# The gate rows spread over the partitions by a TensorE product instead of by DMA through device memory

### What is the reference?

```python
def rmsnorm(x, g):
    x32 = x.astype(jnp.float32)
    y = x32 * lax.rsqrt(jnp.mean(x32 * x32, axis=-1, keepdims=True) + EPS)
    return (y * g.astype(jnp.float32)).astype(x.dtype)

def trunk_layer(l, x, cond, w_ada, b_ada, norm_pre, norm_post, w_in, w_out,
                attn_sink, pool_w, pool_scale, sgu_norm, sgu_w, sgu_b,
                rope, ctx_k, ctx_v):
    ...
    mod = jax.nn.silu(cond) @ w_ada[l] + b_ada[l]
    shift, scale, gate = jnp.split(mod[:, None, :], 3, axis=-1)
    h = rmsnorm(x, norm_pre[l]) * (1 + scale) + shift
    proj = h @ w_in[l]
    ...
    x = x + gate * rmsnorm(o @ w_out[l], norm_post[l])
    return x, k, v

def reference(x_prompt, x_sample, cache_k, cache_v, c, c_ctx, w_ada, b_ada, norm_pre, norm_post,
              w_in, w_out, attn_sink, pool_w, pool_scale, sgu_norm, sgu_w, sgu_b):
    ...
    for l in range(DEPTH):
        ...
        xp, kp, vp = trunk_layer(l, xp, cond_ctx, w_ada, b_ada, norm_pre, norm_post, w_in, w_out,
        ...
        xs, _, _ = trunk_layer(l, xs, c, w_ada, b_ada, norm_pre, norm_post, w_in, w_out,
        ...
```

### What does the change do?

The gate rows no longer go through device memory. When a gate block is finished, VectorE puts it into `gate_parts` in fp32r: the rounded value in the two rows of each group, and by a factor of -1 on the second two the remainder of the rounding. A constant selector, `row_select`, loaded at the start and copied once to fp32r on ScalarE, has ones in the rows of one condition. For each out chunk and condition TensorE multiplies a 32-row slice of the selector with the 32 rows of `gate_parts`, which puts the gate row into all 128 partitions of a side bank, and ScalarE copies the bank to `silu`. These entries now stand at steps 10 and 12 of the out chunks, 7 and 9 in the last of a layer, where the reads stood at 6 and 7; they take part in the turns of the side banks. The two stores and the 16 broadcast reads are gone. The first use of `ident` waits for the three constants together.

```diff
         if kind == "out":
 
             for n in range(2):
-                put(c, 6 + n, "gate_y", c, n)
+                put(c, (7 if c in LAST else 10) + 2 * n, "gate_y", c, n)
             if c not in LAST:
                 for t in range(TOKS):
                     put(nxt, t, "evac", c, t)
...
                 put(L1 + 1, 9 * n // 4, "lane_sum", half, i, j // 2, j % 2)
         put(L1 + 1, 9 * SUM_LOADS * (half + 1) + 2, "fold", half)
     put(10, 5, "cols", SCALE_BLOCK)
-    put(9, 2, "gate_store", 0)
-    put(L1 + 9, 8, "gate_store", 1)
     return at
 
 
 
-SIDE = {"first_ada", "first_cols", "cols", "h", "ada", "turn", "turn_p", "pv", "scores", "o", "dft_ctx", "dft_lat",
+SIDE = {"first_ada", "first_cols", "cols", "h", "gate_y", "ada", "turn", "turn_p", "pv", "scores", "o", "dft_ctx", "dft_lat",
         "dft_ch", "pool", "pool_mix", "mix", "fold", "wide_fold"}
 
 
...
 
 def hybrid_step(nc, x_prompt, x_sample, cond_cols, w_ada, first_cols, ada_rows, norm_rows, w_in, w_out, cache_kt,
                 cache_v, sink_units, pool_w, pool_scale, sgu_norm, sgu_wt, sgu_bt,
-                identity, fold_select, rope, window_mask, dft, pool_mats,
+                identity, row_select, fold_select, minus_lo_rows, rope, window_mask, dft, pool_mats,
                 y_prompt, y_sample, new_k, new_v):
     table = timetable()
     side = [e for p in places() for e in table.get(p, ()) if e[0] in SIDE]
...
         w_hi = tensor("w_hi", [WRING, 2, CW], F32R)
         w_lo = tensor("w_lo", [WRING, 2, CW], F32R)
         ident = tensor("ident", [P])
+        row_sel = tensor("row_sel", [2, P])
         fold_sel = tensor("fold_sel", [2, 32])
+        row_sel_r = tensor("row_sel_r", [2, P], F32R)
+        minus_lo = tensor("minus_lo", [1])
         cond = tensor("cond", [KT, 32])
         cond_in = tensor("cond_in", [KT, 2])
         scale_t = tensor("scale_t", [KT, 2])
...
         lanes = tensor("lanes", [2, LANES], at=place[0])
         rows = tensor("rows", [CW])
         gate = tensor("gate", [CW])
-        spare = tensor("spare", [CW])
+        gate_parts = tensor("gate_parts", [CW], F32R)
         bias_rows = tensor("bias_rows", [CW])
         weight_rows = tensor("weight_rows", [CW])
         silu = tensor("silu", [2, CW])
...
         pool_ctx = pool_m[:, 0:512].rearrange("p (g n) -> p g n", g=4)
         pool_own = pool_m[:, 512:1536].rearrange("p (a g n) -> p a g n", a=2, g=4)
         pool_cross = pool_m[:, 1536:1600].rearrange("p (a g n) -> p a g n", a=2, g=4)
-
-        gate_rows = nc.dram_tensor("gate_rows", (2, N_OUT, 2, CW), F32).ap()
 
         bank = [ctx.enter_context(nc.psum_tensor(f"bank{i}", [P, CW], F32)) for i in range(8)]
 
...
         x_mean = sem("x_mean")
         x_root = sem("x_root")
         x_scale = sem("x_scale")
-        gate_stored = sem("gate_stored")
-        gate_in = [sem("gate_in0"), sem("gate_in1")]
+        rows_selectable = sem("rows_selectable")
         xn_ready = sem("xn_ready")
         xn_act = sem("xn_act")
         ln_var_ready = sem("ln_var_ready")
...
 
             pool.dma_start(ident[:, :], identity).then_inc(const_in, 16)
             pool.dma_start(first_c[:, :, :], first_cols).then_inc(first_in, 16)
+            pool.dma_start(row_sel[:, :, :], row_select).then_inc(const_in, 16)
+            pool.dma_start(minus_lo[:, :], minus_lo_rows).then_inc(const_in, 16)
             pool.dma_start(fold_sel[:, :, :], fold_select).then_inc(fold_in, 16)
 
             wait_full(pool, "first_ada", len(STAGES) - 1, 3)
...
                 elif what == "first_cols":
                     b = e[1]
                     wait_free(pe, "first_ada", b, ENTRIES[b] - 1)
-                    pe.wait_ge(const_in, 16)
+                    pe.wait_ge(const_in, 48)
                     for i in range(ENTRIES[b]):
                         last = pe.transpose(out[:, i * P:(i + 1) * P], (rows, gate)[b % 2][:, i * P:(i + 1) * P],
                                             ident[:, :])
...
                     wait_acc(pe, gate_of(layer, k), TOKS - 1)
                     for t in range(TOKS):
                         last = pe.transpose(out[:, t * P:(t + 1) * P], mixed[:, t, k * P:(k + 1) * P], ident[:, :])
+                elif what == "gate_y":
+                    c, n_cond = e[1:]
+                    layer, _, col = CHUNKS[c]
+                    j = col // CW
+                    pe.wait_ge(rows_done, NORM_BLOCKS.index(GATE_BLOCK[layer]) + 1)
+                    pe.wait_ge(rows_selectable, 1)
+
+                    last = pe.matmul(out[:, :], row_sel_r[32 * j:32 * j + 32, n_cond, :],
+                                     gate_parts[32 * j:32 * j + 32, :], start=True, stop=True)
                 elif what == "turn":
                     c, t = e[1:]
                     if (c, t) in nth_roped:
...
                                               side_bank(e)[:, i * GROUP:(i + 1) * GROUP], ACT.Identity,
                                               bias=sgu_b_sb[:, h:h + 1], scale=1.0)
                     freed(last, e)
-                elif what == "gate_store":
-                    layer = e[1]
-                    m = GATE_BLOCK[layer]
-                    act.wait_ge(rows_done, NORM_BLOCKS.index(m) + 1)
-                    for j in range(N_OUT):
-                        act.dma_start(gate_rows[layer, j], (gate, junk)[layer][32 * j:32 * j + 2, :])\
-                            .then_inc(gate_stored, 16)
                 elif what == "gate_y":
                     c, n_cond = e[1:]
-                    layer, _, col = CHUNKS[c]
                     if n_cond == 0:
 
                         wait_acc(act, c - 1, TOKS - 1)
-                        act.wait_ge(gate_stored, 16 * N_OUT * (layer + 1))
-                    act.dma_start(silu[:, n_cond, :],
-                                  gate_rows[layer, col // CW, n_cond:n_cond + 1, :].partition_broadcast(P))\
-                        .then_inc(gate_in[n_cond], 16)
+                    wait_full(act, *e)
+                    freed(act.activation(silu[:, n_cond, :], side_bank(e)[:, :], ACT.Copy), e)
                 elif what == "first_weights":
                     round_half(e[1])
                 elif what == "xn":
...
             norm_x()
             for j in range(PIECES):
                 norm_piece(0, j)
+            act.wait_ge(const_in, 48)
+            act.activation(row_sel_r[:, :, :], row_sel[:, :, :], ACT.Copy).then_inc(rows_selectable, 1)
             for p in places():
                 ahead = half_ahead(p)
                 if ahead is not None and p[1] < FIRST:
...
                 dve.wait_ge(weight_in, 16 * (NORM_BLOCKS.index(m) + 1))
                 last = dve.scalar_tensor_tensor(out=dst[:, :], in0=dst[:, :], scalar=1.0 if m == SCALE_BLOCK else 0.0,
                                                 in1=weight_rows[:, :], op0=ALU.add, op1=ALU.mult)
+                if m in GATE_BLOCK:
+                    then_own(last)
+                    dve.wait_ge(const_in, 48)
+                    then_own(dve.tensor_copy(gate_parts[:, :], dst[:, :]))
+                    last = dve.scalar_tensor_tensor(out=gate_parts[:, :], in0=gate_parts[:, :].bitcast(F32),
+                                                    scalar=minus_lo[:, 0:1], in1=dst[:, :],
+                                                    op0=ALU.mult, op1=ALU.add)
                 last.then_inc(rows_done, 1)
 
             def norm_x(layer):
...
             def y_mix(c, t):
 
                 n_cond = min(t, 1)
-                dve.wait_ge(gate_in[n_cond], 16 * (nth_out[c] + 1))
+                wait_free(dve, "gate_y", c, n_cond)
                 dve.wait_ge(y_squared, TOKS * nth_out[c] + t + 1)
                 then_own(dve.tensor_reduce(stat[:, 0, t:t + 1], sq[:, t, :], AX.X, ALU.add))
                 dve.tensor_scalar(stat[:, 1, t:t + 1], stat[:, 0, t:t + 1], 1.0 / D, EPS, ALU.mult, ALU.add)\
...
                         dve.wait_ge(bias_in, 16 * (BIAS_ORDER.index(m) + 1))
 
                         wait_full(dve, *{0: ("first_cols", len(STAGES) - 1), 1: ("first_cols", len(STAGES) - 1),
-                                         2: ("cols", SCALE_BLOCK), 3: ("cols", SCALE_BLOCK)}[m])
+                                         2: ("cols", SCALE_BLOCK), 3: ("gate_y", L1 - 1, 1)}[m])
                         freed(dve.tensor_tensor(dst[:, :], side_bank(e)[:, :], bias_rows[:, :], ALU.add), e)
                     else:
 
...
                     if n == 0:
 
                         wait_full(dve, "cols", SHIFT_BLOCK)
+                        wait_full(dve, "gate_y", L1 - 1, 1)
                         wait_free(dve, "ada", GATE_BLOCK[1], 0, SEAM_ADA)
                     if half and i == j == c_ == 0:
                         wait_full(dve, "fold", 0)
...
 
                         dve.wait_ge(y_squared, TOKS * nth_out[c] + t + 1)
                         n_cond = min(t, 1)
-                        dve.wait_ge(gate_in[n_cond], 16 * (nth_out[c] + 1))
```

(11 more changed lines are left out.)

### What does the profiler show before the change?

The page is one execution under the profiler, slowest core; times in us unless marked ns, Lnnn a source line. Parts: engine busy times, 40 slices in busy tenths (PEclk is TensorE's granted clock), DMA queues, the critical chain, the costliest instruction groups (busy, mean ns, idle before and its releaser), DMA issues.

```text
span 1171.9 us, 13814 instructions
## 1 busy us (share of the span) xinstructions
PE 1116.5 (95%) x5388; PEld 874.3 (75%) x5388; DVE 713.5 (61%) x981; ACT 413.4 (35%) x643; POOL 49.8 (4%) x96
## 2 busy tenths in 40 slices
PE   3999999999999999999999699999999999999996
PEld 1555667877877877787787488888878888788885
DVE  3444455687787885578894653566746764353335
ACT  4323234333355342233332772223333323233332
POOL 0000010000000001001111000000000000000000
PEclk9999999999999999999999899999999999999998
DMA  9999984664666477567778343446355556334423
GB/s 313 359 315 283 324 275 151 233 216 155 240 219 239 156 257 287 199 216 234 256 272 310 130 144 117 153 145 217 125 179 180 184 175 214 110 126 162 131 85 107
DMA packets 120112, 240.07 MB, mean 205 GB/s; under 512 B 5696, under 2 KB 42592, under 8 KB 116976
## 3 DMA queue, kind: packets, MB, share of 16 engines
q1 hardware_dynamic: 105776, 190.86, 48.0%
q0 software_dynamic: 11360, 40.95, 10.7%
q10 hardware_dynamic: 2912, 7.39, 1.9%
HBM read 235.47 MB, written 3.70 MB: 204 GB/s over the span
## 4 chain that ended last, share of the span: by engine, by line
PE 76%; DMA 8%; DVE 7%; issue 4%; ACT 3%; SPq 2%; DVEq 0%; ACTq 0%
PE bank L814 22%; PE bank L816 21%; PE bank L815 21%; DMA raw_first<-in_w_ada 4%; DMA wide_raw<-in_w_ada 3%; DVE w_lo L1242 2%; DVE wide L1416 2%; PE bank L931 1%; PE bank L752 1%; SPq L617 1%; ACT silu L1078 1%; DVE x L1292 1%; PE bank L838 1%; PE bank L914 1%; PE bank L976 1%
## 5 line engine op out<-in xcount | busy, mean ns | idle before, releaser
L814 PE MATMUL bank<-w_hi,h_op 128*128 128x512 f32 x1128 | 463.6, 411 | 4.3 <-DVE w_lo L1242 3.9
L816 PE MATMUL bank<-w_hi,h_op 128*128 128x512 f32 x1128 | 442.9, 393 | 0.0
L815 PE MATMUL bank<-w_lo,h_op 128*128 128x512 f32 x1128 | 441.8, 392 | 0.0
L1242 DVE TENSOR_TENSOR w_lo<-raw,w_hi 128x1024 fp32r<-128x1024 f32 x224 | 273.2, 1221 | 171.8 <-ACT w_hi L1013 171.7
L1013 ACT ACTIVATE w_hi<-raw 128x1024 fp32r<-128x1024 f32 x224 | 234.4, 1054 | 277.3 <-PE bank L816 266.2
L814 PEld LDWEIGHTS bank<-w_hi,h_op 128*128 128x128 f32 x1128 | 213.2, 189 | 78.5 <-issue 31.5
L816 PEld LDWEIGHTS bank<-w_hi,h_op 128*128 128x128 f32 x1128 | 212.7, 189 | 47.2
L815 PEld LDWEIGHTS bank<-w_lo,h_op 128*128 128x128 f32 x1128 | 213.6, 189 | 39.9 <-issue 0.7
L1416 DVE SCALAR_TENSOR_TENSOR wide<-wide_raw,cond,wide 128x1024 f32<-128x1024 f32 x120 | 151.9, 1276 | 18.6 <-DMA wide_raw<-in_w_ada 18.6
L814 PE MATMUL bank<-w_hi,o_low 128*128 128x512 f32 x192 | 76.3, 397 | 0.9 <-DVE w_lo L1242 0.8
L816 PE MATMUL bank<-w_hi,o_low 128*128 128x512 f32 x192 | 74.9, 390 | 0.0
(11 more groups left out here) (182 smaller groups left out, 772.7 us busy)
## 6 DMA issues: line engine op xcount, KB each, us to landing
raw<-in_w_in SPq DMA_DIRECT2D x68, 1024.0 KB, 6.2
raw_first<-in_w_ada SPq DMA_DIRECT2D x64, 512.0 KB, 7.9
raw<-in_w_ada SPq DMA_DIRECT2D x32, 1024.0 KB, 5.5
wide_raw<-in_w_ada POOLq DMA_DIRECT2D x64, 512.0 KB, 4.5
raw<-in_w_out SPq DMA_DIRECT2D x32, 1024.0 KB, 5.2
raw<-in_w_in SPq DMA_DIRECT2D x24, 512.0 KB, 6.9
silu<-gate_rows ACTq DMA_DIRECT2D x16, 256.0 KB, 4.4
x<-in_x_sample SPq DMA_DIRECT2D x2, 1024.0 KB, 8.7
```

Source lines behind the costliest of these rows:

```text
L814: pe.matmul(out, operand(layer, kind, 0, k, t), hi, start=k == begin, stop=False)
L815: pe.matmul(out, operand(layer, kind, 0, k, t), lo, start=False, stop=False)
L816: last = pe.matmul(out, operand(layer, kind, 1, k, t), hi, start=False, stop=k == end)
L1242: dve.tensor_tensor(w_lo[:, half % WRING, :, :].rearrange("p k n -> p (k n)"), src, hi, ALU.subtract)\
```

### What were the times without the change?

| | before |
|---|---|
| time, median of 3 runs | 1172.09 us (1172.07 to 1173.76) |
| time of the profiled execution | 1173.76 us |
| its span | 1171.9 us |
| TensorE (PE) busy | 1116.5 us, 95% |
| VectorE (DVE) busy | 713.5 us, 61% |
| ScalarE (ACT) busy | 413.4 us, 35% |
| mean DMA rate | 205 GB/s |

### What did the forecast say?

TensorE was taken to set the pace where the change acts; 3.6 (products) + 1.0 (waiting) + 0.4 (opening) - 0.7 (credit) = +4.3 us gave 1176.4 us, range 1173.6 to 1179.4, slower at 0.75.

### Faster or slower?

Run time went up by 0.96%.

The changed kernel took 1183.72 us (median of 4 runs, 1182.51 to 1185.13) against 1172.59 us before (1172.07 to 1173.76): 11.1 us more. The ratio is 1.0096, 95% interval 1.0083 to 1.011, so it is slower. The profiled execution took 1183.69 us with a span of 1181.6 us, 9.7 us more than the span before. TensorE was busy for 1126.5 us (1116.5 us before), VectorE for 715.6 us and ScalarE for 421.4 us.

The account below looks back on a forecast made before the run.

Parts of the forecast that it names:

- the frame: Out chunks of both layers: TensorE sets the pace, added products are paid for, lighter DMA repays at most 1.8 us.
- the credit: Removing the 16 copies of 256 KB lightens traffic for the wide sums: 0.7 us of the 1.8 us waiting saved.
- 16 selecting products: TensorE, two for each of 8 out chunks: 512 columns at 0.227 us each, 3.6 us added.
- Waiting in the last chunks: Last chunk of each layer: the copy after step 9 delays roundings and split before step 12; 0.5 us twice, 1.0 us.
- The opening: Opening, where DMA engines are full: loading 0.13 MB of selector at 314 GB/s adds 0.4 us.
- The path to "not slower": Out chunks: all 1.8 us of waiting goes, copies fit ScalarE's slack; +1.8 us, 1173.9 us; within 0.2% given 0.2.

Follow-up runs that it names:

- full rows: The changed kernel with the selecting product reading all 128 rows of selector and gate parts instead of 32: 1179.64 us, ratio 1.0062 to the kernel before.
- late loads: The changed kernel with 128-row selecting products, steps 5 and 7 in the last chunks, and both constants loaded behind the opening: 1173.60 us, ratio 1.0016.
- full rows and earlier: The changed kernel with 128-row selecting products and steps 5 and 7 in place of 7 and 9 in the last chunks: 1176.22 us, ratio 1.0034.

### Why was the prediction wrong?

The prediction said slower by 4.3 us, 1176.4 us, at most 1179.4 us. The kernel became slower by 11.1 us, 1183.7 us. The direction and the frame held: TensorE is full where the change acts (all of 120 us from 1020 to 1140 us, before and after), so that work put into its stream is paid for. Two terms of the sum were clearly too small, a third may have been, and the credit was too small as well.

**The main cause: 16 selecting products, put at 3.6 us, cost 9.9 us.** The step that failed took the distance between products of one shape (0.227 us) for a product of another shape. The selecting product uses 32 rows of the array, its neighbours 128. Its start comes 0.32 us after the product before it, the next one 0.41 us later and the one after that 0.34 us later: 0.62 us in all, 0.39 us of it for going into the other shape and back. A chunk with two of them takes 33.97 us where it took 32.64 us, which makes 0.66 us each; so 9.9 us is if anything too low. With a selector and gate parts of all 128 rows, and the rest kept, the distances around the product were 0.23 us, the chunk took 33.11 us and the kernel 1179.64 us, 4.1 us less. With each 32-row product issued twice in a row the second added 0.25 us, and the kernel took 4.9 us more, where 16 further costs of 0.62 us would be 9.9. So neither the semaphore waits nor the new operands and bank of the product cost the time, but the change of shape. The Trainium skill, "TensorEngine Tiling (Array Packing)", section "Tiling Modes", says that changing the tiling mode, and not only the tile, drains TensorE; the distances of 0.32 and 0.41 us in and out, and the 0.25 us that a second product in the same mode added, agree.

The timed 4.1 us is less than the 16 x 0.39 = 6.3 us of the distances. The intervals of the ratios (1.0083 to 1.011 with 32 rows, 1.0041 to 1.0084 with 128) allow both. In the traces 1.3 us of what is missing arose before the first out chunk, where the kernels do the same work and single executions differ by up to 2.7 us; why they do is open.

**Waiting in the last chunks, put at 1.0 us, cost about 2.9 us.** The prediction saw that the second copy to `silu` comes after step 9 and ahead of the two last roundings, and that the last split would be late. It left out the table load of 1.28 us and the square root of 0.20 us, which the timetable puts between these roundings. TensorE sat idle for 1.3 us before step 12 in each layer. With the products at steps 5 and 7 in place of 7 and 9 this wait was gone and the kernel took 1180.86 us, 2.9 us less.

**The opening, put at 0.4 us: what it cost is open, between nothing and 2.6 us.** The bytes of the two new constants were priced and nothing else. But between 8 and 10 us the DMA engines moved 162 to 213 GB/s with the new loads and 426 to 434 GB/s without, while the tokens and the first weights were being fetched. A tile of the tokens landed later (ScalarE started on it at 13.2 in place of 11.3 us), and the first weight product started at 28.4 to 28.8 us in place of 27.0 us. With both constants loaded behind the opening (on top of 128 rows and the earlier steps in the last chunks) the DMA share at 8 to 10 us was 0.96 to 0.98, the first weight product started at 26.9 us and the kernel took 1173.60 us, where it took 1176.22 us with the loads in the opening; by the ratios to the kernel before the difference is 2.1 us (1.0034, 1.0024 to 1.0045, against 1.0016, 1.0007 to 1.0025). That run also moved the making of the selector on ScalarE and the wait for the identity. Two things speak against so much in the changed kernel itself: in its trace the delay is gone by the first out chunk, which it reaches 1.0 us ahead of the kernel before (505.07 against 506.08 us). And the kernel before with only the constant of 4 bytes for each partition loaded in the opening had in its trace the same late first product (28.6 us), but cost nothing measurable (ratio 1.0002, 0.999 to 1.0013). Whether the 128 KB selector costs time alone, or only both together, wasn't tried.

**The credit, put at 0.7 us, was about 2.1 us.** TensorE's waits for splits in ordinary chunks fell from 4.7 to 2.6 us; the 1.8 us between 500 and 645 us went entirely. In all six traces without the 16 broadcast reads these waits are 2.5 to 2.8 us, in both with them 4.7 and 5.7 us. That the reads caused the difference is likely, but no run took them away alone.

Together, without the opening: 9.9 + 2.9 - 2.1 = 10.7 us. In the traces the changed kernel is 1.0 us ahead at the first out chunk and 9.7 us behind at the end, which are the same 10.7 us; timed were 11.1 us. From the runs that take out one thing after another: full rows 4.1, then earlier steps 3.4, then late loads 2.6, and 1.5 us left over the kernel before, 11.6 us in all, because the kernel before took 1172.09 us beside the last of them and 1172.59 us beside the change. The main cause and the second are settled, their sizes to about 2 us. The path to "not slower" that the prediction named, all waits gone and 1.8 us left, came close only with the products at 128 rows, the copies earlier and the loads late: 1173.60 us, still slower by 1.5 us (ratio 1.0016, 1.0007 to 1.0025).

### What carries over to other kernels?

Before a small product is put into a full stream of TensorE, compare its rows and columns with those of its neighbours; here it was cheaper to multiply 128 rows with zeros in 96 of them (0.23 us) than 32 rows (0.62 us). When a copy is put ahead of work with little slack, write down everything that the engine does between there and the deadline from the timetable, table loads too. Constants that are used late are better loaded behind an opening that DMA bounds: here moving two of them out was part of a step that took 2.6 us off, though 0.5 KB alone cost nothing measurable.

### What was not expected of the hardware?

- A product of 32 rows between products of 128 rows, all with 512 columns of fp32r: starts 0.32, 0.41 and 0.34 us apart in place of 0.227 us. A second one of 32 rows behind the first: 0.25 us more.
- Two constants of 128 KB and 0.5 KB on the software queue, loaded beside 3 MB of tokens and the first weights, went with a drop of the DMA share from 1.02 to 0.57 and 0.41 for two microseconds. In all five traces with both it was 0.40 to 0.76 there; with the 0.5 KB alone, in one trace, 0.67 and 0.86.
- The granted clock was lower for some microseconds near 866 us in three traces (before, the change, full rows and earlier) and not in the five others, so not by the edit. From 860 to 872 us, before and with full rows:

```profile
860.00:872.00 12.00, 9.95 (x38) 7.96 (x37) 10.74 (x12) 2.61 (x3) 0.00 (x0) 0.86 0.35 103
```

```profile
860.00:872.00 12.00, 9.96 (x44) 7.03 (x42) 10.12 (x12) 2.61 (x3) 0.00 (x0) 1.00 0.27 87
```

  A mean of 0.86 over 12 us is 3.4 us at the lower of the two levels (12 x 0.14 / 0.5), 1.2 in place of 2.4 GHz, and takes 1.7 us from the stream. Single traces of these kernels differ by that much for this reason alone.
